# Hand-placed activation table loads, and one group of transposes moved, in the expert loop of an fp32 trunk kernel

## The chip, the core and the metric

One core of a Trainium2 chip runs the whole program. The metric is device time in microseconds (us); the kernel before took 1955.29 us (median of three runs, 1954.01 to 1959.0). Engines: TensorE (PE; its weight loads PEld), VectorE (DVE), ScalarE (ACT), GpSimd (POOL), SyncE (SP).

## The reference

A two-layer backbone over 256 context and 256 latent tokens of width 1024. Each layer: modulated RMSNorm, one input projection into a gated linear recurrence (4 heads of 128) and a pooling group, an output projection, a gated residual; then a feed-forward part: dense SwiGLU in layer 0, and in layer 1, for the latent tokens, SwiGLU of the top 2 of 8 experts:

```python
def moe_swiglu(h, w_router, wg, wu, wd):
    ...
    top_logits, top_idx = lax.top_k(logits, TOP_K)
    top_w = jax.nn.softmax(top_logits, axis=-1)
    combine = jnp.einsum('blk,blke->ble', top_w, jax.nn.one_hot(top_idx, N_EXPERTS, dtype=jnp.float32))
    out = jnp.zeros(h.shape, jnp.float32)
    for e in range(N_EXPERTS):
        out = out + combine[..., e:e + 1] * swiglu(h, wg[e], wu[e], wd[e]).astype(jnp.float32)
```

An expert has 1024 x 3584 gate and up weights and 3584 x 1024 down weights, in fp32. The output is the latent stream after a last RMSNorm.

## The kernel before, in words

**Split matmuls.** Every fp32 operand is split in two: a high part in fp32r (ScalarE, ACT.Copy) and a low part, the rest (VectorE, subtract). A product is three matmuls: high x high, high x low, low x high. So each weight passes ScalarE (w_hi), then VectorE (w_lo), then TensorE.

**Weight stream.** SyncE loads units of 128 x 2048 (1 MB) into a ring (line 444 in the expert loop). A unit is used in two half units; each is split into one of NS = 4 slots of w_hi and w_lo. mhi on ScalarE (line 542) may write the slot of half unit s + 4 when TensorE has used half unit s; mlo on VectorE (line 808, in the helper tt) follows it.

**The expert loop.** All tokens of an expert fit one block of 128 slots (a second pass is there for the case that they don't). An expert is 84 half units in the order of MOE_ORDER: the 3584 hidden columns in FC = 7 chunks of 512; gate and up of a chunk ("g", "u", two units each), and after them the down products ("d") of the chunk before; the down products of the last chunk (6) close the expert. What ScalarE and VectorE do besides the weights is fixed by M_EVENTS: after the half unit with that number, and ahead of its own mhi or mlo for s + 4, an engine does the listed events. "gate": Silu of the gate bank into msil (ScalarE, line 764). "up": msil times the up bank into mh (VectorE). TensorE transposes mh (hidden_tr, line 1728, four transposes into bank 4 or 5). "ht": ScalarE copies the high part out (line 767), VectorE makes the low part (u_lo, line 808). "gather": the same for the next expert's token rows, which rows_tr (line 1687, eight transposes into banks 2 and 3) has transposed (ScalarE line 752). After half unit 83 ScalarE copies the expert's result rows out (line 779), and GpSimd stores them by an indirect DMA. GpSimd collects the stored rows during the last expert (line 1299).

For the chunks 0 to 5 the transposes stand ahead of the first up unit of the next chunk. For chunk 6 they stand after all down products of chunk 5, ahead of rows_tr and of chunk 6's own down products (lines 1753 to 1756).

**Activation functions.** ScalarE uses Exp, Silu, Sqrt and Sigmoid, beside Copy, Identity and Square. The kernel before does not say when their tables are loaded: the tool chain puts a load (ACT_TABLE_LOAD) ahead of an activation whose table may not be there, 29 in one execution. The loads stand at lines 575, 576, 556 (three), 598, 617, 623 (two), 695 (two), 717 and 740, and in the loop at 542 and 764, once per expert each.

Of the kernel before, what the change touches and what calls it, by code (L numbers as in the profile page):

```python
# [132 lines left out]
def bass_hybrid_trunk(nc, xt, cb_in, vecs, ada_p, ada_t, ws, wp_rows, rw_rows, ms, cf32, masks, out):  # L133
# [8 lines left out]
    with st:  # L142
# [134 lines left out]
        for n_, (kind, c_, b_) in enumerate(MOE_ORDER):  # L277
            if b_ == 1 and n_ > 3:
                ev = M_EVENTS.setdefault(2 * n_ + 1, [])
                if kind == "g":  # L280
                    ev += [("gate", c_), ("ht", c_ - 1)]
                elif kind == "u":
                    ev += [("up", c_)]
                elif c_ == FC - 2:
                    ev += [("ht", FC - 1), ("gather", 0)]

        B = [st.enter_context(nc.psum_tensor(f"bank{i}", [128, 512], f32)) for i in range(8)]

# [229 lines left out]
        def _(act):  # L518
# [48 lines left out]
            def modulated(n, l, w):  # L567

                for kt in range(KT):
                    mod_hi(n, l, w, kt)  # L570


            act.wait_ge(ones_ready, 4)
            act.wait_ge(d_ready, 1)
            nc.scalar.activation(lbt[:, 0:2, :], lbt[:, 0:2, :], ACT.Exp).then_inc(e_ready, 1)
            nc.scalar.activation(c_col[:], vec[:, V_C:V_C + 2 * KT].rearrange("p (s k) -> p k s", s=2),
                                 ACT.Silu).then_inc(silu_ready, 1)
            act.wait_ge(c_in, 16)
            for s_ in range(2):
                nc.scalar.activation(c_b[:, s_, :], c_b[:, s_, :], ACT.Silu).then_inc(silu_ready, 1)  # L580
            for kt in range(KT):
                square(0, 0, kt)

            def first():

                root(0, 0)
                his(1)
                act.wait_ge(bcast_mm, 1)
                nc.scalar.activation(rs_b, B[6][:], ACT.Copy).then_inc(rs_ready, 1)
                for kt in range(KT):  # L590
                    if kt < ADA_PE:
                        act.wait_ge(shift_ready, 1)
                    mod_hi(0, 0, 0, kt)
                    his(1)
                his(2)
                for hh in range(HEADS):
                    act.wait_ge(first_mm, hh + 1)
                    nc.scalar.activation(heads_view(f_t[0], hh, 0), B[2 + hh][:].rearrange("p (c n) -> p c n", c=NCH),
                                         ACT.Sigmoid).then_inc(proj_ev[0], 1)
                for hh in range(HEADS):  # L600
                    if hh < HEADS - 1:
                        act.wait_ge(first_mm, HEADS + hh + 1)
                    else:
                        act.wait_ge(sub_used, KT)
                    nc.scalar.activation(heads_view(q_t, hh, 0), SB[hh][:].rearrange("p (c n) -> p c n", n=128),
                                         ACT.Copy, scale=HD ** -0.5).then_inc(proj_ev[0], 1)
                his(1)
# [22 lines left out]
            def mixer(l):  # L630
                n, c0 = MIX[l], c0s[l]
                if l:
                    root(n, 0)
                    his(LAST_F)
                    modulated(n, l, 0)

                def proj(kind):
                    for hh in range(HEADS):
                        mixer_proj(l, kind, hh, S0[f"{kind}{l}"] + hh)

                def token_major(name, dst, chunks, ev, ks_):

                    for k in ks_:
                        act.wait_ge(sub_used, S0[name] + k + 1)
                        if k == 3:
                            for c in chunks:
                                nc.scalar.activation(dst[:, c, :], B[2 + c][:], ACT.Copy).then_inc(ev, 1)
                        his(1)

                if l:  # L650
                    proj("f0")
                    proj("q")
                else:
                    first()
                token_major(f"i{l}", v_t, range(NCH), i_ev, range(4))
                proj("f1")

                def keys_tm(d):

                    for g in range(3):  # L660
                        c = order[d][g]
                        act.wait_ge(kst_tr[l][d], g + 1)
                        nc.scalar.activation(ks[:, c * 512:(c + 1) * 512], SB[g][:], ACT.Copy).then_inc(kst_ev[l][d], 1)

                def pool_out(g):

                    act.wait_ge(pool_mm, 4 * l + g + 1)
                    nc.scalar.activation(u_hi[:, 4 + g, c0:], B[2 + g][:, c0:], ACT.Copy,
                                         scale=vec[:, V_PSC + 4 * l + g:V_PSC + 4 * l + g + 1]).then_inc(pool_hi, 1)

                keys_tm(0)
                token_major(f"pv{l}", pv, outs_ch[l], pv_ev[l], range(2))
                for n_, c in enumerate(outs_ch[l]):
                    act.wait_ge(o_mm[l][0], n_ + 1)
                    nc.scalar.activation(o_t[:, :, c * 128:(c + 1) * 128],
                                         SB[c][:].rearrange("p (h n) -> p h n", h=HEADS),
                                         ACT.Copy).then_inc(o_ev[l][0], 1)
                token_major(f"pv{l}", pv, outs_ch[l], pv_ev[l], range(2, 4))
                proj("g")
                for g in range(4):  # L680
                    act.wait_ge(diff_mm[l], g + 1)
                    nc.scalar.activation(diff[:, g, c0:], B[2 + g][:, c0:], ACT.Copy).then_inc(diff_ev, 1)
                pool_out(0)
                pool_out(1)
                keys_tm(1)
                pool_out(2)
                pool_out(3)
                his(NS)

                act.wait_ge(o_ev[l][1], len(outs_ch[l]))  # L690
                for hh in range(HEADS):
                    nc.scalar.activation(sq_o[:, hh, c0:], o_t[:, hh, c0:], ACT.Square).then_inc(osq, 1)
                act.wait_ge(oms, HEADS * l + HEADS)
                per_head = lambda ap: ap.rearrange("p (h c) -> p h c", h=HEADS)[:, :, c0 // 128:]
                nc.scalar.activation(per_head(stat[:]), per_head(B[6][:, 0:HEADS * NCH]), ACT.Sqrt,
                                     bias=eps_t[:]).then_inc(orstd, 1)
                for hh in range(HEADS):
                    act.wait_ge(a_f, HEADS * l + hh + 1)
                    nc.scalar.activation(u_hi[:, hh, c0:], a32[:, hh, c0:], ACT.Copy).then_inc(a_hi, 1)
                base = S0[f"wo{l}"]  # L700
                for j in range(8):
                    act.wait_ge(sub_used, base + j + 1)
                    if l and j >= NS:
                        mhi(j - NS)
                    his(1)
                    square(FFN[l], c0, j)

            mixer(0)
            root(FFN[0], 0)
            modulated(FFN[0], 0, 1)  # L710

            for i in range(FFN_IT):
                for b in range(2):
# [3 lines left out]
                    nc.scalar.activation(sil[:, b, :], B[2 * b][:], ACT.Silu).then_inc(sil_ready, 1)  # L717
                    his(2)

            for f in range(22):  # L720
                act.wait_ge(hid_ready, f + 1)
                act.wait_ge(sub_used, S0["down"] + max(0, f - KT + 1))
                nc.scalar.activation(u_hi[:, f % KT, :], hid[:, f, :], ACT.Copy).then_inc(hs_hi, 1)
                if f >= KT:
                    his(1)
# [4 lines left out]
                square(MIX[1], 0, kt)  # L730
            mixer(1)
            root(FFN[1], CTX)
            for kt in range(KT):
                act.wait_ge(hn_ready, KT * FFN[1] + kt + 1)
                nc.scalar.activation(v32[:, kt, :], v32[:, kt, :], ACT.Identity,
                                     bias=mod[:, 1, 3 * KT + kt, 1:2]).then_inc(uh_ready, 1)


            act.wait_ge(rt_in, 1)
            nc.scalar.activation(r_e, r_d, ACT.Exp).then_inc(e_ready, 1)  # L740
            for g in range(4):
                act.wait_ge(vtok_tr, g + 1)
                nc.scalar.activation(vtok[:, g // 2, (g % 2) * 512:(g % 2 + 1) * 512], B[2 + g][:], ACT.Copy).then_inc(vtok_ev, 1)
# [37 lines left out]
                        mhi(s + NS, it)  # L781
            for nb in range(2):
                nc.scalar.activation(y_hi[:, 512 * nb:512 * (nb + 1)], B[6 + nb][:], ACT.Copy, scale=w_slot).then_inc(y_h, 1)
            for kt in range(KT):
                square(4, CTX, kt)
            root(4, CTX)
# [560 lines left out]
        def _(pe):  # L1347
# [371 lines left out]
            with pe.Fori(0, npass) as ps:  # L1719
                with pe.Fori(0, NE) as e:  # L1720
# [12 lines left out]
                    for n, (kind, c, b) in enumerate(MOE_ORDER):  # L1733
# [16 lines left out]
                            ins.then_inc(s_tr, 1)  # L1750
                        if b == 0 and kind == "d" and c == 0:
                            pe.wait_ge(s_ev, it + 2)
                        if b == 0 and kind == "d":
                            if c == FC - 1:
                                hidden_tr(c)
                                rows_tr(it + 1)
                            pe.wait_ge(ht_l, it * FC + (c + 1))
                        for half in range(2):
# [155 lines left out]
```

## Time and profile before

| | |
|---|---|
| median of three runs | 1955.29 us |
| the profiled execution | 1955.67 us |
| its span in the trace | 1953.9 us |
| busy share: TensorE, VectorE, ScalarE, GpSimd | 94%, 80%, 55%, 5% |
| mean granted clock of TensorE | 0.975 |
| DMA | 495.55 MB, mean 254 GB/s |
| expert loop | about 951 to 1931 us of the span |

The profile is one execution. A line of the timeline gives start, duration, engine, source line, operation, output and inputs, and in brackets the engine's idle time ahead of it with what ended it. Merged lines (x3) give the whole stretch. Line 808 is a helper: the tiles tell which operation it is. A matmul is shown longer than the distance to the next, because matmuls overlap.

### The profile page before, as it was taken

The numbers are of one execution on the slowest core, as the hardware profiler recorded it, in microseconds if no ns is written. First come the engines' busy times: TensorE is split into PE (matmuls) and PEld (weight loads), VectorE is DVE, ScalarE is ACT, GpSimd is POOL, SyncE is SP. The second block draws the span as 40 slices with busy tenths as digits, with TensorE's granted clock in tenths as the row PEclk, the third lists the DMA queues.
The fourth block names the chain that finished last, engine by engine and source line by source line (L and its number), as shares of the span: only waits on it lengthen the run. The fifth ranks groups of instructions, "written<-read, shape, count | busy, mean of one in ns | idle before, by whom it ended". The sixth has DMA issues, their size and how long they took to land.

```text
span 1953.9 us, 25627 instructions
## 1 busy us (share of the span) xinstructions
PE 1846.2 (94%) x8932; PEld 1542.8 (79%) x8932; DVE 1561.2 (80%) x1884; ACT 1079.1 (55%) x1252; POOL 96.5 (5%) x133
## 2 busy tenths in 40 slices
PE   5899988899999989998999999999999999999997
PEld 4688877788887878897788787887878878788775
DVE  7985778767677746566699898998989989899896
ACT  3312132322223233224587888878888788887875
POOL 0000002000000010001000000000000000000100
PEclk9999999899999999999799999999999999999998
DMA  7421233355554423126499999999999999999993
GB/s 307 171 97 67 91 140 119 111 191 196 202 185 172 157 81 108 65 78 252 163 386 365 368 374 355 386 363 371 370 359 385 363 369 375 357 381 368 382 383 135
DMA packets 76384, 495.55 MB, mean 254 GB/s; under 512 B 8608, under 2 KB 8864, under 8 KB 22688
## 3 DMA queue, kind: packets, MB, share of 16 engines
q1 hardware_dynamic: 61488, 439.65, 58.5%
q0 software_dynamic: 14832, 55.06, 8.0%
q8 instruction: 40, 0.66, 0.1%
q14 instruction: 24, 0.20, 0.0%
HBM read 486.80 MB, written 7.86 MB: 253 GB/s over the span
## 4 chain that ended last, share of the span: by engine, by line
PE 83%; DVE 8%; issue 3%; ACT 3%; DMA 1%; POOL 1%; ACTq 0%; DVEq 0%; SPq 0%; POOLq 0%
PE bank L1356 19%; PE bank L1358 19%; PE bank L1357 18%; PE bank L1767 5%; PE bank L1770 5%; PE bank L1768 5%; PE bank L1498 4%; DVE w_lo L799 1%; DVE spill L881 1%; PE bank L1728 1%; ACT w_hi L542 1%; DVE arena L808 1%; DVE arena L881 1%; DVE w_lo L808 1%; PE bank L1364 1%
## 5 line engine op out<-in xcount | busy, mean ns | idle before, releaser
L808 DVE TENSOR_TENSOR w_lo<-raw,w_hi 128x1024 fp32r<-128x1024 f32 x452 | 547.5, 1232 | 74.3 <-ACT w_hi L542 57.2
L542 ACT ACTIVATE w_hi<-raw 128x1024 fp32r<-128x1024 f32 x452 | 473.2, 1062 | 99.3 <-PE bank L1358 77.0
L1356 PE MATMUL bank<-w_hi,u_hi 128*128 128x512 f32 x1008 | 403.2, 400 | 12.1 <-DVE w_lo L808 8.9
L1358 PE MATMUL bank<-w_hi,u_lo 128*128 128x512 f32 x1008 | 394.0, 391 | 0.0
L1357 PE MATMUL bank<-w_lo,u_hi 128*128 128x512 f32 x1008 | 393.1, 390 | 0.0
L1356 PE MATMUL bank<-u_hi,w_hi 128*128 128x512 f32 (+1 forms) x912 | 349.4, 383 | 28.1 <-DVE w_lo L799 15.4
L1357 PE MATMUL bank<-u_lo,w_hi 128*128 128x512 f32 (+1 forms) x912 | 344.9, 378 | 0.0
L1358 PE MATMUL bank<-u_hi,w_lo 128*128 128x512 f32 (+1 forms) x912 | 344.5, 378 | 0.0
L808 DVE TENSOR_TENSOR w_lo<-arena,w_hi 128x1024 fp32r<-128x1024 f32 x224 | 271.5, 1222 | 11.8
L542 ACT ACTIVATE w_hi<-arena 128x1024 fp32r<-128x1024 f32 x224 | 236.1, 1061 | 54.7 <-PE bank L1770 54.7
L529 ACT ACTIVATE w_hi<-raw 128x1024 fp32r<-128x1024 f32 x130 | 136.2, 1055 | 198.0 <-PE bank L1358 176.4
L799 DVE TENSOR_TENSOR w_lo<-raw,w_hi 128x1024 fp32r<-128x1024 f32 x130 | 158.3, 1223 | 101.0 <-ACT w_hi L529 100.9
L1356 PEld LDWEIGHTS bank<-w_hi,u_hi 128*128 128x128 f32 x1008 | 189.9, 188 | 56.3 <-DVE w_lo L808 16.0
L1356 PEld LDWEIGHTS bank<-u_hi,w_hi 128*128 128x128 f32 x912 | 174.1, 191 | 67.3 <-issue 24.9
L1358 PEld LDWEIGHTS bank<-w_hi,u_lo 128*128 128x128 f32 x1008 | 189.6, 188 | 41.1
L1357 PEld LDWEIGHTS bank<-w_lo,u_hi 128*128 128x128 f32 x1008 | 190.2, 189 | 36.4
L1358 PEld LDWEIGHTS bank<-u_hi,w_lo 128*128 128x128 f32 x912 | 173.8, 191 | 31.9
L1357 PEld LDWEIGHTS bank<-u_lo,w_hi 128*128 128x128 f32 x912 | 174.3, 191 | 30.8 <-issue 0.2
L1767 PE MATMUL bank<-w_hi,u_hi 128*128 128x512 f32 x448 | 175.3, 391 | 5.0 <-DVE u_lo L808 5.0
L1768 PE MATMUL bank<-w_lo,u_hi 128*128 128x512 f32 x448 | 174.4, 389 | 0.0
L1770 PE MATMUL bank<-w_hi,u_lo 128*128 128x512 f32 x448 | 138.0, 389 | 0.0
L808 DVE TENSOR_TENSOR arena<-arena 128x1024 f32<-128x1024 f32 (+7 forms) x106 | 85.3, 849 | 62.7 <-PE bank L1498 55.7
(182 smaller groups left out, 1705.4 us busy)
## 6 DMA issues: line engine op xcount, KB each, us to landing
raw<-in_ms SPq DMA_DIRECT2D x226, 1024.0 KB, 7.1
arena<-in_ms SPq DMA_DIRECT2D x112, 1024.0 KB, 7.1
raw<-in_ws SPq DMA_DIRECT2D x68, 1024.0 KB, 4.9
raw<-in_ada_t POOLq DMA_DIRECT2D x72, 512.0 KB, 3.8
arena<-in_ada_t SPq DMA_DIRECT2D x6, 1024.0 KB, 20.8
arena<-in_ada_t POOLq DMA_DIRECT2D x8, 512.0 KB, 6.4
h<-in_xt SPq DMA_DIRECT2D x2, 1024.0 KB, 9.0
y_rows<-arena POOLq DMA_DIRECT2D x4, 512.0 KB, 8.2
```

The lines of the kernel that those rows point to most:

```text
L529: nc.scalar.activation(shaped(w_hi[:, j % NS, :], strided), half_of(raw[:, u % NR, :], half, strided), ACT.Copy).then_inc(hi_done, 1)
L542: nc.scalar.activation(w_hi[:, (S0["moe"] + s) % NS, :], half_of(m_slot(n % NRM), s % 2, 0), ACT.Copy).then_inc(hi_done, 1)
L799: nc.vector.tensor_tensor(shaped(w_lo[:, j % NS, :], strided), half_of(raw[:, u % NR, :], half, strided), shaped(w_hi[:, j % NS, :], strid ...
L808: return nc.vector.tensor_tensor(out, a, b, op)
L881: ins = nc.vector.tensor_tensor_reduce(spent, ada_buf(n), c_b[:, s_, :], 1.0, vec[:, b0:b0 + 1], ALU.mult, ALU.add, mod[:, l, blk, s_:s_ + 1])
L1356: mm(out, lh, rh, start=start, stop=False)
L1357: mm(out, lh, rl, start=False, stop=False)
L1358: return mm(out, ll, rh, start=False, stop=stop)
L1498: ins = mm(SB[2 * (L % 2) + g][:, t * 64:(t + 1) * 64], ks[:, ti * 128:(ti + 1) * 128], seg(qp, ti, 1, m, qh), start=True, stop=True)
L1767: mm(B[6 + nb][:], lh, wh[:, cc], start=first, stop=False)
L1768: mm(B[6 + nb][:], lh, wl[:, cc], start=False, stop=False)
L1770: ins = mm(B[6 + nb][:], ll, wh[:, nb * 512:(nb + 1) * 512], start=False, stop=final)
```

## The change

Table loads are written out (14 calls are executed, none of them in the expert loop), and the transposes of chunk 6 stand between the two units of chunk 5's down products; the events move with them.

```diff
                 elif c_ == FC - 2:
-                    ev += [("ht", FC - 1), ("gather", 0)]
+                    ev += [("gather", 0)]
+                    M_EVENTS.setdefault(2 * n_, []).append(("ht", FC - 1))
...
+            table = nc.scalar.preload_act_table
+            table(ACT.Exp)
             act.wait_ge(ones_ready, 4)
             act.wait_ge(d_ready, 1)
             nc.scalar.activation(lbt[:, 0:2, :], lbt[:, 0:2, :], ACT.Exp).then_inc(e_ready, 1)
+            table(ACT.Silu)
             nc.scalar.activation(c_col[:], vec[:, V_C:V_C + 2 * KT].rearrange("p (s k) -> p k s", s=2),
                                  ACT.Silu).then_inc(silu_ready, 1)
...
+            table(ACT.Sqrt)
             for kt in range(KT):
                 square(0, 0, kt)
...
                 nc.scalar.activation(rs_b, B[6][:], ACT.Copy).then_inc(rs_ready, 1)
+                table(ACT.Sigmoid)
...
                     modulated(n, l, 0)
+                    table(ACT.Sigmoid)
...
+                table(ACT.Silu)
                 keys_tm(0)
...
                 proj("g")
+                table(ACT.Sqrt)
...
             modulated(FFN[0], 0, 1)
+            table(ACT.Silu)
...
+            table(ACT.Sqrt)
             for f in range(22):
                 act.wait_ge(hid_ready, f + 1)
...
             root(FFN[1], CTX)
+            table(ACT.Exp)
...
             nc.scalar.activation(r_e, r_d, ACT.Exp).then_inc(e_ready, 1)
+            table(ACT.Silu)
...
+            table(ACT.Sqrt)
             for kt in range(KT):
                 square(4, CTX, kt)
             root(4, CTX)
...
                         if b == 0 and kind == "d" and c == 0:
                             pe.wait_ge(s_ev, it + 2)
+                        if b == 1 and kind == "d" and c == FC - 2:
+                            hidden_tr(FC - 1)
                         if b == 0 and kind == "d":
                             if c == FC - 1:
-                                hidden_tr(c)
                                 rows_tr(it + 1)
                             pe.wait_ge(ht_l, it * FC + (c + 1))
```

## Rows read from the trace of the kernel before

**Rows 1.** The page: TensorE's busy time, and the chain that ended last, by engine.
```profile
PE 1846.2 (94%) x8932; PEld 1542.8 (79%) x8932; DVE 1561.2 (80%) x1884; ACT 1079.1 (55%) x1252; POOL 96.5 (5%) x133
...
PE 83%; DVE 8%; issue 3%; ACT 3%; DMA 1%; POOL 1%; ACTq 0%; DVEq 0%; SPq 0%; POOLq 0%
```
**Rows 2.** Windows: one pass; us, busy by engine, granted clock, DMA share, GB/s.
```profile
1072.69:1194.76 122.07, 120.45 (x552) 99.14 (x551) 110.83 (x106) 99.84 (x107) 1.95 (x2) 1.00 0.94 369
```
**Rows 3.** TensorE's waits, 950 to 1930 us (total, times, longest); table loads (busy, mean ns).
```profile
PE bank L1356 <- DVE w_lo L808: 8.9, 16, 1.7
PE bank L1767 <- DVE u_lo L808: 5.0, 8, 0.6
...
L542 ACT ACT_TABLE_LOAD x8 | 10.3, 1283 | 0.1
L764 ACT ACT_TABLE_LOAD x8 | 10.3, 1283 | 0.5 <-PE bank L1358 0.4
```
**Rows 4.** Timeline, TensorE, first expert: four transposes with no wait behind them.
```profile
969.48 0.60 PE L1728 MATMUL bank<-cst,arena 128*128 128x128 f32 x4
969.83 0.48 PE L1356 MATMUL bank<-w_hi,u_hi 128*128 128x512 f32 x1
970.15 0.40 PE L1357 MATMUL bank<-w_lo,u_hi 128*128 128x512 f32 x1
```
**Rows 5.** Timeline, first expert, from chunk 6's hidden product to its down products.
```profile
1060.87 0.68 DVE L808 TENSOR_TENSOR arena<-arena,bank 128x512 f32<-128x512 f32 x1
...
1065.67 1.04 PE L1687 MATMUL bank<-cst,arena 128*128 128x128 f32 x8
...
1066.50 1.88 DVE L808 TENSOR_TENSOR u_lo<-bank,u_hi 128x512 fp32r<-128x512 f32 x3
...
1067.33 0.49 PE L1767 MATMUL bank<-w_hi,u_hi 128*128 128x512 f32 x1 [0.62 <-DVE u_lo L808]
```
**Rows 6.** Timeline, start of the second expert: ScalarE, VectorE and TensorE.
```profile
1075.50 1.28 ACT L542 ACT_TABLE_LOAD   x1
...
1076.80 2.95 ACT L542 ACTIVATE w_hi<-raw 128x1024 fp32r<-128x1024 f32 x3
...
1077.89 3.50 DVE L808 TENSOR_TENSOR w_lo<-raw,w_hi 128x1024 fp32r<-128x1024 f32 x3 [1.15 <-ACT w_hi L542]
...
1078.16 0.40 PE L1358 MATMUL bank<-w_hi,u_lo 128*128 128x512 f32 x1
1079.17 0.51 PE L1356 MATMUL bank<-w_hi,u_hi 128*128 128x512 f32 x1 [0.61 <-DVE w_lo L808]
1079.51 0.40 PE L1357 MATMUL bank<-w_lo,u_hi 128*128 128x512 f32 x1
...
1083.92 0.50 PE L1356 MATMUL bank<-w_hi,u_hi 128*128 128x512 f32 x1 [0.38 <-DVE w_lo L808]
```
**Rows 7.** Timeline, TensorE, first expert: the wait at the same place.
```profile
961.84 0.50 PE L1356 MATMUL bank<-w_hi,u_hi 128*128 128x512 f32 x1 [0.18 <-DVE w_lo L808]
```
**Rows 8.** Timeline, layer 1: ScalarE ahead of the key copies, TensorE behind them.
```profile
827.37 1.05 ACT L529 ACTIVATE w_hi<-raw 128x1024 fp32r<-128x1024 f32 x1
...
830.75 0.49 PE L1516 MATMUL bank<-arena 128*128 128x128 f32 x3
```
**Rows 9.** Layer 0: timeline, TensorE's waits; windows, 203 to 206 us.
```profile
90.78 0.50 PE L1356 MATMUL bank<-w_hi,u_hi 128*128 128x512 f32 x1 [1.23 <-ACT arena L598]
...
97.49 3.84 PE L1486 MATMUL bank<-arena 128*128 128x128 f32 x32 [0.98 <-DVE arena L808]
...
203.00:206.00 3.00, 3.00 (x11) 2.61 (x11) 1.72 (x2) 0.00 (x0) 0.00 (x0) 0.50 0.00 0
```
**Rows 10.** DMA: all queues, 1840 to 1868 us; time to landing of L444, one pass.
```profile
DMA packets 1648, 11.52 MB, mean 411 GB/s; under 512 B 178, under 2 KB 178, under 8 KB 306
...
DMA to landing us min/median/max: 5.3/6.9/8.5
```
**Rows 11.** Timeline, VectorE, last expert, while POOL adds the collected rows.
```profile
1855.21 7.68 DVE L808 TENSOR_TENSOR w_lo<-raw,w_hi 128x1024 fp32r<-128x1024 f32 x3
```

## The prediction

> **What bounds the kernel now.** I read the page first: TensorE is busy 1846 us of 1953.9 and carries 83% of the chain that ended last [rows 1]. So time can be saved only where TensorE waits, and the change's parts must each be set against a wait of TensorE. The change touches the expert loop, so I cut out one pass of it: 122.07 us, in which VectorE is busy 110.8 us and ScalarE 99.8, at the full granted clock (1.00) and 369 GB/s of weights [rows 2]. Three engines in step with little slack: whatever delays ScalarE by a microsecond can reach TensorE. Next the waits inside the loop's stretch: TensorE waited 16 times for a low part of a weight (w_lo) and 8 times for the low part of the transposed hidden values (u_lo) [rows 3]. Eight experts run, so the second wait is one per expert, the first about two. The same stretch has 16 table loads, one per expert ahead of a weight copy (L542), one ahead of the Silu (L764) [rows 3]. The timeline then shows which wait belongs to which load, and what each costs. A wait's own number is too small, as matmuls overlap; I go by starts, which stand 0.227 us apart in a steady run.
>
> **Part 1, the seam before the last down chunk.** Before, chunk 6 is transposed (L1728, four transposes) only after all down products of chunk 5, then eight transposes of the next expert's rows (L1687), and then TensorE needs the low part that VectorE makes from ScalarE's copy of the first four. Transposes start 0.11 us apart and one takes 0.27 (four take 0.60, eight 1.04), and a matmul that need not wait starts 0.02 us after the last one [rows 4, 5]. The last of the eight starts at 1065.67 + 1.04 - 0.27 = 1066.44, so the product could start at 1066.46; it starts at 1067.33 [rows 5]. Loss 0.87 us, once per expert: 8 x 0.87 = 7.0 us.
> After, the four transposes stand ahead of the second unit of chunk 5's down products, with two half units (2 x 6 x 0.227 = 2.7 us) and the eight row transposes between them and their use. The stalled run shows what copy and low part need: from 1065.67, when the fourth transpose has started, to the product at 1067.33 they took 1.7 us [rows 5], so they are there in time. What the move issues is the same: four transposes, one copy, one subtraction, no DMA. Is anything queued behind the new wait? TensorE now waits for the hidden product of chunk 6 one unit earlier. VectorE makes that product from 1060.87 to 1061.55, and TensorE comes to the new place at about 1062.3 (1065.67 less four transposes, 0.44, and thirteen matmuls, 2.95) [rows 5]: 0.7 us to spare, so it costs nothing. On ScalarE the copy stands ahead of the high part of half unit 82, which must wait for half unit 78 in any case; on VectorE the 0.7 us subtraction stands ahead of the low part of 82, which was ready by 1066.5 [rows 5], will be by about 1067, and is used two half units after 1066.46, at 1069.2. Cover remains. Two places where TensorE passes from matmuls to transposes instead of one: rows 4 show no charge for that beyond the 0.11 us each. Part 1: -7.0 us, bounds -5.5 (0.2 us of delay left per seam) and -7.0.
>
> **Part 2, the two table loads in the loop.** At an expert's start ScalarE has just copied the result rows out, is late, and then has a load from 1075.50 to 1076.78 between two weight copies [rows 6]. The next low parts start at 1077.89, and TensorE, whose last product started at 1078.16, starts the next at 1079.17 and the one after at 1079.51 [rows 6]. Undisturbed this last would be 1078.16 + 2 x 0.227 = 1078.61: loss 0.90, that is the shown wait of 0.61 plus 0.29. The second load, before the Silu, leads to the wait of 0.38 at 1083.92 [rows 6], by the same addition 0.67. The first expert has no late ScalarE behind it and only the second stall, shown as 0.18 [rows 7], so 0.47. Sum: 7 x 0.90 + 7 x 0.67 + 0.47 = 11.5 us.
> Does all of it come back? Without the load the next high part can start where the load does, 1075.5, and ends near 1076.5. VectorE's low parts run 1.17 us apart (three in 3.50) [rows 6]; the one before begins as the load does, when its high part is done, so the wanted one starts near 1076.7 and ends near 1077.9; TensorE wants it at 1078.39, its weights 0.2 us earlier. Margin 0.3 us: just enough. What is late next is VectorE's chain itself. For the Silu the margin is wider: 1.28 us saved against 0.67. I take the whole 11.5; bounds 5 (the first stall half stays) and 11.5. The granted clock is 1.00 throughout the loop at 2.4 GHz, so nothing of it comes or goes there [rows 2].
>
> **Part 3, the loads placed by hand elsewhere.** Fourteen loads remain, against 13 outside the loop before, now at the end of the preceding phase. Most stand where ScalarE idled. The one that worries me is ahead of the key copies in layer 1: there ScalarE goes from a weight copy (827.37, 1.05 us) straight on to the three copies [rows 8], so 1.28 us more moves the end of the first copy (0.6 us) to 830.3; TensorE takes it up at 830.75 [rows 8]. It costs nothing by 0.4 us. In layer 0 the load ahead of the first Sigmoids goes away, which made TensorE wait 1.23 us, but the next product waits 0.98 for VectorE anyway [rows 9], and VectorE does not start sooner; TensorE only waits later. Gain 0, bounds +1.2 and 0 us of saving. The granted clock falls to 0.50 (1.2 GHz) in some spells between the large stages, as from 203 to 206 us [rows 9]; a spell of 6 us more or less there is 3 us, which I keep in the range.
> The Trainium skill (ScalarE: Activation LUTs, What ACT_TABLE_LOAD costs) speaks against such bare loads: every switch costs about 2.66 us, a drain of 1.38 added to the load. Here the next instruction follows the load with no such gap (1075.50 + 1.28, next copy at 1076.80), so I use 1.28. By the page's figure the load in layer 1 would hold TensorE up by an estimated 1 us and another before the dense down products 0.5, and the sum would be 1.5 us smaller.
>
> **Sum.** 7.0 + 11.5 = 18.5 us; with the second decimals 6.96 + 6.30 + 4.69 + 0.47 = 18.4. The profiled execution took 1955.67 us (its span 1953.9 and 1.8 around it); it becomes 1937.3. The median shown is 0.4 below that execution, so I say 1936.9 us, 0.94% faster. What a measurement of this kernel can tell from no change is about 0.3%, 5.9 us.
>
> **Rivals.**
> *A, the forecast*, 0.79, own range 1933.5 to 1941.
> *B, only half of it comes back.* The margin of 0.3 us at the expert's start is thin, and the loop's branch or VectorE's chain may eat it, so that the stall after the result copies stays: 7 x 0.90 = 6.3 us less, 1943.2 us. For it: VectorE is busy 91% of the pass. Against: with no load it has 1.4 us less idle time to make up. 0.07.
> *C, the weights don't come faster.* The loop draws 369 GB/s [rows 2]. If that were the supply's limit, every saved wait would turn into a wait of ScalarE for a DMA and the loop's time would stay: 1955.3 us. Against: in one stretch of the last expert the same queues moved 411 GB/s on average [rows 10], and 45.0 MB per pass (369 x 122.07) at that rate take 110 us, 10 us less than the 119.8 I forecast for a pass; and a unit lands within 8.5 us of its issue [rows 10], while its slot is refilled some 13 us before use (five units of 2.7 us). 0.05. The Trainium skill (DMA: Bandwidth & Descriptors, Specifications) gives a limit of about 358 GB/s from memory for one core; by it this rival would decide, with no gain in the loop. The trace disagrees: 369 over a whole pass and 411 in that stretch are both above it.
> *D, the change doesn't do what it says:* the loop still holds its loads, because the tool chain puts them in by itself. Only Part 1 acts: 1955.3 - 7.0 = 1948.3 us. Against: the Copy and Identity that surround the Silus run in this kernel under every table already. 0.06.
> *E, slower.* The place is the new wait of TensorE for chunk 6's hidden product, with two half units of down products held behind it. It costs nothing while VectorE is less than 0.7 us later than now. Where POOL works at the same time, VectorE takes 7.68 us for three low parts instead of 3.50 [rows 11], 4.2 us late. Were it that late at every expert, TensorE would stand 3.5 us there, less the 2.3 us saved per expert (18.4 / 8): +1.2 x 8, about 1965 us. It decides from a lateness of 3.0 us on. Against: POOL does that work in one expert only, at another place of the pass. 0.03.
>
> **How the numbers follow.** Time: that of A. Range 1933 to 1944: below, A's 1936.9 less the bounds of the Sigmoid wait (1.2) and of stalls that shift in the last expert and in the clock (2.5); above, it takes in B at 1943.2. Left out are C, D and E and the edges of A, together some 0.17. Faster by over 0.3% (below 1949.4): A, B and D, 0.92. Within: C, 0.05. Slower: E, 0.03.
>
> **What would show it.** A pass of 119.7 us instead of 122.07; no table load among L542 and L764; TensorE's waits for w_lo in the loop down from 16 to one or two, those of the last expert; the wait of L1767 for u_lo gone; the four transposes 2.7 us ahead of the eight. No wait of ScalarE for in_ms in the loop. I am wrong if a wait remains at the fifth half unit of each expert (B), if ScalarE waits for a DMA (C), or if the moved L1728 shows a wait for VectorE (E).

## The result, and the profile after

The changed kernel takes 1936.62 us (median of four runs, 1932.62 to 1938.92) where the kernel before took 1954.65 beside it (four runs). The ratio is 0.9897, with a 95% interval of 0.988 to 0.9914: some 20 us faster, between 17 and 23. The forecast was 1936.9, in a range of 1933 to 1944. The profiled execution is the fastest of the four: 1932.62 us, span 1930.8.

In the changed kernel the three matmuls of a product stand at lines 1370 to 1372, those of the down products at 1782 to 1785, the transposes of the hidden values at 1742, of the next rows at 1701; the high parts at 543, the low parts at 822, Silu at 777. One pass, from one expert's row transposes to the next one's, by windows (columns as in rows 2):

```profile
1061.36:1180.92 119.56, 119.56 (x552) 99.27 (x551) 110.83 (x106) 97.21 (x104) 1.96 (x2) 1.00 0.96 376
```
TensorE is busy 119.56 us of 119.56: nothing is left to wait for in a pass. It was 120.45 of 122.07 [rows 2]; the forecast was 119.7. ScalarE is 2.6 us less busy, its two loads. The waits that are left in the loop, of TensorE and (the last two lines) of ScalarE for its weight copies (view of 945 to 1930 us; its other waits of TensorE lie behind the loop):

```profile
PE bank L1370 <- DVE w_lo L822: 1.7, 1, 1.7
PE bank L1370 <- DVE u_lo L822: 1.5, 1, 1.5
...
ACT w_hi L543 <- PE bank L1372: 80.8, 246, 2.6
ACT w_hi L543 <- PE bank L1785: 58.6, 200, 0.3
```
Of 16 waits for w_lo one is left, in the last expert, and the eight ahead of the down products [rows 3] are gone. The 1.5 us stand at the loop's very start. ScalarE waits for TensorE to free its slots and never for a DMA, though the weights come at 376 GB/s and not 369.

The seam in the first expert, by the timeline (in the file of the changed kernel):

```profile
1056.52 0.68 DVE L822 TENSOR_TENSOR arena<-arena,bank 128x512 f32<-128x512 f32 x1
...
1058.17 0.60 PE L1742 MATMUL bank<-cst,arena 128*128 128x128 f32 x4
...
1059.34 0.58 ACT L780 ACTIVATE u_hi<-bank 128x512 fp32r<-128x512 f32 x1
...
1060.60 0.68 DVE L822 TENSOR_TENSOR u_lo<-bank,u_hi 128x512 fp32r<-128x512 f32 x1
...
1061.36 1.03 PE L1701 MATMUL bank<-cst,arena 128*128 128x128 f32 x8
...
1062.15 0.48 PE L1782 MATMUL bank<-w_hi,u_hi 128*128 128x512 f32 x1
```
The four transposes stand 3.2 us ahead of the eight. The low part, begun at 1060.60, is ready at 1061.28, and the product starts at 1062.15, 0.79 us after the eight begin and without a wait; before it was 1.66 us after them [rows 5]. The difference is the 0.87 us of Part 1. The hidden product ends at 1057.20, 0.97 us before TensorE comes for it.

The start of the second expert, with TensorE's first product of the fifth half unit:

```profile
1068.06 1.27 ACT L792 ACTIVATE arena<-bank,arena 128x512 f32<-128x512 f32 x2 [0.45 <-PE bank L1785]
1069.21 3.90 ACT L543 ACTIVATE w_hi<-raw 128x1024 fp32r<-128x1024 f32 x4
...
1070.31 5.92 DVE L822 TENSOR_TENSOR w_lo<-raw,w_hi 128x1024 fp32r<-128x1024 f32 x5 [1.44 <-ACT w_hi L543]
...
1073.14 0.39 PE L1370 MATMUL bank<-w_hi,u_hi 128*128 128x512 f32 x1
...
1073.42 0.60 ACT L777 ACTIVATE arena<-bank 128x512 f32<-128x512 f32 x1 [0.31 <-PE bank L1372]
```
Four weight copies in a row and no load; VectorE still idles 1.44 us behind the result copies, but then has five low parts in one stretch, and TensorE shows no wait: the low part for the fifth half unit is ready 0.48 us before TensorE starts on it. The Silu follows with no load either.

The loop as a whole, from the last gather's transposes to the scatter's start: 979.6 us before, 960.7 after, 18.9 less; the forecast was 18.4. Of the rest of the 23.1 us between the two spans (1953.9 and 1930.8), 3.9 us lie ahead of the loop and 0.3 behind it.

### The profile page after: what moved, and what is told of

It is laid out like the page before. It is cut to its first block, busy times and chain, and to the rows that moved or that the text cites. A ratio compares the mean times of both kernels' runs of the same rounds, so it can differ in the third digit from the quotient of the medians.

```text
span 1930.8 us, 25612 instructions
## 1 busy us (share of the span) xinstructions
PE 1834.2 (95%) x8932; PEld 1540.2 (80%) x8932; DVE 1560.4 (81%) x1884; ACT 1059.8 (55%) x1237; POOL 96.3 (5%) x133
## 4 chain that ended last, share of the span: by engine, by line
PE 87%; DVE 8%; issue 2%; DMA 1%; ACT 1%; POOL 1%; DVEq 0%; SPq 0%; ACTq 0%; POOLq 0%
PE bank L1370 20%; PE bank L1372 20%; PE bank L1371 20%; PE bank L1785 5%; PE bank L1782 5%; PE bank L1783 5%; PE bank L1512 4%; DVE w_lo L813 1%; DVE spill L895 1%; PE bank L1742 1%; DVE arena L822 1%; DVE arena L895 1%; DVE raw L895 1%; PE bank L1378 1%; PE bank L1540 1%
```

## The experiments

**Each part alone.** Edit of the first: the changed kernel without the moved transposes, so with its table loads alone.

```diff
-                    ev += [("gather", 0)]
-                    M_EVENTS.setdefault(2 * n_, []).append(("ht", FC - 1))
+                    ev += [("ht", FC - 1), ("gather", 0)]
...
-                        if b == 1 and kind == "d" and c == FC - 2:
-                            hidden_tr(FC - 1)
...
+                                hidden_tr(c)
```


> The table loads by hand alone, transposes of chunk 6 back in their old place. Additive theory: the two stalls at an expert's start go (0.90 and 0.67 us per pass), the seam's 0.87 us stays: a pass of 120.5 us, TensorE waits 8 times 0.6 us for u_lo and once for w_lo, whole kernel 11.5 us (0.6%) below the kernel before. Rival (shared lateness): with ScalarE early, the seam's copy comes early as well and most of the whole gain is here: a pass below 119.9 us, 16 to 19 us gained.

Measured: ratio to the kernel before 0.9941 [0.9923, 0.9959]; the loop 967.5 us, 12.1 less than before; a pass 120.43 us, 0.87 more than with both parts. What TensorE waited for, 955 to 1900 us:

```profile
PE bank L1780 <- DVE u_lo L821: 4.3, 7, 0.6
PE bank L1369 <- DVE w_lo L821: 1.7, 1, 1.7
```
The waits for u_lo stay, seven in this window, the others go.

The second: the changed kernel without its table() calls, so that the tool chain places them again and the transposes alone are moved (two of the lines shown).

```diff
-            table = nc.scalar.preload_act_table
-            table(ACT.Exp)
...
-            table(ACT.Silu)
```


> The moved transposes alone, table loads left to the tool chain (16 in the loop). Additive theory: a pass of 121.2 us, no wait for u_lo ahead of the last down chunk, the 16 waits for w_lo unchanged (0.6 and 0.4 us shown), whole kernel 7.0 us (0.36%) below the kernel before. Rival (the wait only moves): the time won at the seam is lost again at the expert's start, where ScalarE is late anyway: first wait 1.4 instead of 0.6 us, a pass of 122.0, no gain.

Measured: ratio 0.9969 [0.9959, 0.998]; the loop 972.4 us, 7.2 less than before; a pass 121.18. TensorE's waits:

```profile
PE bank L1357 <- DVE w_lo L809: 8.9, 16, 1.7
```
and the table loads, by groups of instructions:

```profile
L543 ACT ACT_TABLE_LOAD x8 | 10.3, 1283 | 0.1
L765 ACT ACT_TABLE_LOAD x8 | 10.3, 1283 | 0.5 <-PE bank L1359 0.4
```
The parts add up: 12.1 + 7.2 = 19.3 us of the loop, against 18.9 together.

**The loads back by hand.** Are those two loads per expert the cause, or does something else about hand-placed tables gain the time?

```diff
+                        if s == 0:
+                            table(ACT.Exp)
...
+                                if c == 0:
+                                    table(ACT.Silu)
```


> The changed kernel with two loads written into the loop at about the places that the tool chain used (at the expert's start, and ahead of the first gate's waits). All loads outside the loop stay where the change put them. Theory that the loop's loads carry the whole second part: a pass of 121.1 us, 11 to 12 us slower than the changed kernel, waits for w_lo back at 15 or 16. Rival (the loads placed outside the loop carry some of it): a pass below 120.6 us.

Measured: ratio to the kernel before 0.9968 [0.9954, 0.9983]; the loop 972.1 us, 11.4 more than the changed kernel; a pass 121.18, as with the second edit above. TensorE's waits for w_lo are back (view of 955 to 1930 us):

```profile
PE bank L1374 <- DVE w_lo L826: 8.6, 15, 1.7
```
With loads by hand outside the loop and in it, the loop is within 0.3 us of the one with the tool chain's loads (972.4), and so are the ratios (0.9968 and 0.9969). So Part 2 is these sixteen loads, and no gain from the others shows.

**Each load alone.** The prediction charged them separately, 0.90 and 0.67 us.

```diff
+                        if s == 0:
+                            table(ACT.Silu)
```


> The changed kernel with a load of Silu's table once per expert, between the third-slot weight copy of half unit 0 and the next one, where the tool chain had put it before. Rows-of-before theory (each load is charged what it exceeds its local slack by, and the two are separate): 0.90 us per expert for seven experts, some 6.3 us in all, pass 120.45 us instead of 119.56, about seven waits of TensorE for w_lo, one per expert, none at the Silu. Rival (the two loads only hurt together, since one uses up the slack and the other makes the wait): under 2 us, pass within 0.3 us of 119.56. The run with both loads gave 11.4 us back in the loop.

Measured: ratio to the kernel before 0.9949 [0.9934, 0.9964]; the loop 967.2 us, 6.5 more than the changed kernel; a pass 120.51, 0.95 more. The start of the second expert:

```profile
1076.18 1.28 ACT L774 ACT_TABLE_LOAD   x1
...
1078.56 4.63 DVE L824 TENSOR_TENSOR w_lo<-raw,w_hi 128x1024 fp32r<-128x1024 f32 x4 [1.15 <-ACT w_hi L543]
...
1079.84 0.50 PE L1372 MATMUL bank<-w_hi,u_hi 128*128 128x512 f32 x1 [0.65 <-DVE w_lo L824]
...
1080.33 0.58 ACT L779 ACTIVATE arena<-bank 128x512 f32<-128x512 f32 x1
```
The first wait of rows 6, at the fifth half unit, stands there alone, and none follows behind the Silu. Then the other:

```diff
+                                if c == 0:
+                                    table(ACT.Silu)
```


> The changed kernel with a load of Silu's table once per expert, only ahead of chunk 0's Silu. Theory of separate charges: 0.67 us per expert for seven experts and 0.47 for the first, some 5.2 us, or 0.47 for each (3.8 us) if ScalarE has caught up by then as in the first expert; waits of TensorE for w_lo once per expert at the eleventh half unit. Rival (loads hurt only together): under 2 us.

Measured: ratio 0.9922 [0.9897, 0.9947]; the loop 962.1 us, only 1.4 more; a pass 119.77, 0.21 more.

```profile
1077.33 1.28 ACT L776 ACT_TABLE_LOAD   x1
1077.38 0.40 PE L1372 MATMUL bank<-w_hi,u_hi 128*128 128x512 f32 x1
...
1078.63 0.60 ACT L779 ACTIVATE arena<-bank 128x512 f32<-128x512 f32 x1
...
1080.20 1.22 DVE L824 TENSOR_TENSOR w_lo<-raw,w_hi 128x1024 fp32r<-128x1024 f32 x1 [1.07 <-ACT w_hi L543]
...
1081.48 0.50 PE L1372 MATMUL bank<-w_hi,u_hi 128*128 128x512 f32 x1
1081.82 0.39 PE L1373 MATMUL bank<-w_lo,u_hi 128*128 128x512 f32 x1
```
Here the load takes 1.28 us of ScalarE and VectorE idles 1.07 us for it, but TensorE only misses one beat by 0.11 us (1081.48 to 1081.82, not 0.227), at the eighth half unit; the rest of the 0.21 us lies in distances a little over 0.227. The separate charges fall: per pass the loads cost 0.95 and 0.21 alone and 1.62 together (121.18 - 119.56). Behind the first load the second costs 0.67, which is what the trace of before showed.

Why does the second load cost more behind the first? The run with both, at the same place:

```profile
1079.80 0.51 PE L1374 MATMUL bank<-w_hi,u_hi 128*128 128x512 f32 x1 [0.61 <-DVE w_lo L826]
...
1080.41 1.28 ACT L778 ACT_TABLE_LOAD   x1
1081.70 0.60 ACT L781 ACTIVATE arena<-bank 128x512 f32<-128x512 f32 x1
```
Count from TensorE's first product of the fifth half unit. The Silu starts 0.28 us behind it without loads (1073.42 less 1073.14), 1.25 us with the second load alone, 0.49 with the first alone and 1.90 with both. So the second load delays the Silu, and the weight copies behind it, by 0.97 us alone and by 1.41 behind the first. Alone, part of its 1.28 us falls into the 0.31 us that ScalarE idles ahead of the Silu anyway, until the gate bank is ready; with the first load ScalarE is late and has no such idle time. The low part for the eighth half unit is ready 0.99 us ahead of TensorE without loads, and 0.86 us ahead with the first alone. A delay of 0.97 us is just covered by 0.99; one of 1.41 exceeds 0.86 by 0.55, an estimate near the 0.67 measured.

**Is there more supply (rival C)?** The expert loop without the third matmul of every product, so that TensorE has a third less to do; the weights and the other engines' work stay.

```diff
-                                    mm(B[6 + nb][:], lh, wl[:, cc], start=False, stop=False)
-                                for nb in range(2):
-                                    ins = mm(B[6 + nb][:], ll, wh[:, nb * 512:(nb + 1) * 512], start=False, stop=final)
+                                    ins = mm(B[6 + nb][:], lh, wl[:, cc], start=False, stop=final)
...
-                                    ins = mm3(bank[:], xg_hi[:, kt, :], xg_lo[:, kt, :], wh[:, kk * 512:(kk + 1) * 512],
-                                              wl[:, kk * 512:(kk + 1) * 512], kt == 0, kt == KT - 1)
+                                    mm(bank[:], xg_hi[:, kt, :], wh[:, kk * 512:(kk + 1) * 512], start=kt == 0, stop=False)
+                                    ins = mm(bank[:], xg_hi[:, kt, :], wl[:, kk * 512:(kk + 1) * 512], start=False, stop=kt == KT - 1)
```


> The changed kernel without the third product (low half of the activations times high half of the weights) of every split matmul in the expert loop: TensorE's work there falls by a third, to about 80 us per pass; the weights loaded and the work of ScalarE and VectorE stay. Forecast's view (supply has room): VectorE's chain bounds the pass, about 112 us, 45 MB per pass at over 395 GB/s, and ScalarE hardly waits for a DMA. Rival C (369 to 376 GB/s is the supply's limit): the pass stays at 119 to 120 us and ScalarE waits for the weight DMA in most half units. In between, a limit near 385 GB/s: 117 us with waits for the DMA.

Measured: 1835.39 us (one run); a pass 106.8 us. Six passes, by windows:

```profile
1048.09:1688.54 640.45, 583.28 (x2294) 374.49 (x2292) 637.40 (x631) 559.85 (x625) 31.43 (x12) 1.00 1.01 422
```
and what ScalarE waited for in them, for its weight copies:

```profile
ACT w_hi L543 <- DMA raw<-in_ms: 26.5, 56, 0.8
ACT w_hi L543 <- DMA arena<-in_ms: 25.7, 50, 1.2
```
Over 640 us the queues bring 422 GB/s, so 376 is not their limit and rival C falls. VectorE is busy 637.4 of 640.5 us and waited only 1.7 us of it for ScalarE: it is the next bound, 13 us below the changed kernel's pass. The supply has little left there too: the DMA share is 1.01, and ScalarE waits 52 us for a DMA. What it could bring beyond 422 GB/s is open.

**How late may VectorE be (rival E)?** Three more multiplications on VectorE, their results unused, ahead of chunk 6's hidden product.

```diff
+                                for k in range(3 * (c == FC - 1)):
+                                    tt(spill[:, k // 2, k % 2 * 512:k % 2 * 512 + 512], msil, B[1][:], ALU.mult)
```


> The changed kernel with three more multiplications of 128x512 on VectorE (0.68 us each, 2.05 us in all, results unused) ahead of chunk 6's hidden product: the size test of rival E. TensorE's new place for the four transposes has 0.7 us to spare by the forecast, so it should wait about 1.3 us there for VectorE, and the pass is longer by about 1.3 us, 10 us over eight experts (more, up to 2.05 per pass, if VectorE's lateness reaches the low parts too). Rival: the margin is wider than 2 us, since VectorE without its table-load waits runs ahead: no wait and no change. If the margin is nearly none: 2 us, 16 us in all.

Measured: 1947.25 us (one run); the loop 969.3 us, 8.5 more; a pass 120.63, 1.07 more. First expert:

```profile
1062.35 1.88 DVE L822 TENSOR_TENSOR spill<-arena,bank 128x512 bf16<-128x512 f32 x3
1064.14 0.68 DVE L822 TENSOR_TENSOR arena<-arena,bank 128x512 f32<-128x512 f32 x1
...
1064.88 0.66 PE L1744 MATMUL bank<-cst,arena 128*128 128x128 f32 x4 [0.73 <-DVE arena L822]
```
The product is 1.8 us later (it starts at 1064.14, behind three operations from 1062.35) and TensorE waits for it, as rival E has it. The lateness less the cost of a pass, 1.8 - 1.07, leaves 0.7 us of room; the start times of the changed kernel, above, give 0.97. The mechanism is there; its cause, a late VectorE, is not.

**A bare load at the key copies (Part 3).** Two more loads behind the one in layer 1.

```diff
                 table(ACT.Silu)
+                if l:
+                    table(ACT.Exp)
+                    table(ACT.Silu)
                 keys_tm(0)
```


> The changed kernel with two more table loads behind the one ahead of layer 1's key copies (Exp, then Silu again). In the changed kernel's trace the load there runs from 824.84 to 826.12, the first key copy ends at 826.73, and TensorE takes it up at 827.13 without a wait: 0.4 us to spare, as forecast. Theory (a load costs its 1.28 us and nothing around it): ScalarE is 2.57 us later, TensorE waits 2.57 - 0.4 = 2.1 to 2.2 us for the first key copy, the end of the stage moves by as much. By the Trainium skill's figure (ScalarE: Activation LUTs, What ACT_TABLE_LOAD costs; 2.66 us per switch), the two would hold ScalarE up by 5.3 us and TensorE by an estimated 4.9 us.

First the same place in the changed kernel:

```profile
824.84 1.28 ACT L678 ACT_TABLE_LOAD   x1
...
826.13 1.58 ACT L670 ACTIVATE arena<-bank 128x512 f32<-128x512 f32 x3
...
827.13 2.84 PE L1530 MATMUL bank<-arena 128*128 128x128 f32 x24
...
829.72 0.48 PE L1370 MATMUL bank<-w_hi,u_hi 128*128 128x512 f32 x1
```
and with two loads more:

```profile
828.44 1.28 ACT L678 ACT_TABLE_LOAD   x1
829.73 1.28 ACT L680 ACT_TABLE_LOAD   x1
831.01 1.28 ACT L681 ACT_TABLE_LOAD   x1
832.31 1.57 ACT L670 ACTIVATE arena<-bank 128x512 f32<-128x512 f32 x3
...
832.96 4.44 PE L1533 MATMUL bank<-arena 128*128 128x128 f32 x24 [2.04 <-ACT arena L670]
```
The wait is 2.04 us where 2.1 was expected: a load costs 1.28 us here and nothing around it, and the plain change has its 0.4 us to spare (826.73 to 827.13). The Trainium skill (ScalarE: Activation LUTs, What ACT_TABLE_LOAD costs) has about 2.66 us per switch, which would have made it an estimated 4.9; the trace disagrees. But the wait is not all. The windows behind it, in this kernel:

```profile
830.00:833.00 3.00, 0.96 (x5) 0.45 (x4) 0.00 (x0) 2.98 (x4) 0.00 (x0) 1.00 0.77 235
833.00:837.40 4.40, 4.40 (x25) 4.40 (x26) 1.81 (x5) 1.82 (x3) 0.00 (x0) 0.63 0.19 78
```
After the wait the granted clock falls to 0.63 on average, and the 24 small matmuls until the next projection take 4.09 us (832.96 to 837.05), not 2.59 (827.13 to 829.72). From the first load to that projection it is 8.61 us and not 4.88: 3.7 us for 2.57 us of loads.

**A shorter wait ahead of the dense down products.** In the changed kernel TensorE waits for a low part in layer 0, as before the change, and then runs at half clock, by its timeline:

```profile
596.58 0.76 PE L1370 MATMUL bank<-u_hi,w_hi 128*128 128x512 f32 x1 [4.71 <-DVE u_lo L822]
597.14 0.63 PE L1371 MATMUL bank<-u_lo,w_hi 128*128 128x512 f32 x1
597.57 0.63 PE L1372 MATMUL bank<-u_hi,w_lo 128*128 128x512 f32 x1
```
 The run leaves out of VectorE's way, until that low part is made, its last share of the modulation work (ada), and moves the load of Sqrt from ahead of the high parts to ahead of the squares.

```diff
-            table(ACT.Sqrt)
             for f in range(22):
...
+            table(ACT.Sqrt)
             for kt in range(KT):
                 square(MIX[1], 0, kt)
...
-                    ada(2)
+                    if 2 * i + b < 2 * FFN_IT - 1:
+                        ada(2)
```


> An attempt at a faster version: the changed kernel with VectorE's last pair of modulation reductions of the dense layer left for the down phase (which has 14 places for 12), and the Sqrt table loaded after the down copies. In the changed kernel TensorE waits 4.7 us for VectorE between the dense gate/up and down products, and its first ten down products then run at half clock (0.43 us apart). Theory: two reduction pairs of 2.4 us less ahead of the last hidden product, so the wait falls to 2.3 us or less and with it up to 2 us at half clock: 2.4 to 4.4 us below the changed kernel. Rival: the reductions are missed later, as the second modulation of layer 1 or the weights of the down phase wait for VectorE: no gain.

Measured: ratio to the kernel before 0.9894 [0.9876, 0.9911], where the changed kernel has 0.9897: no difference. The wait in this kernel:

```profile
599.16 0.76 PE L1371 MATMUL bank<-u_hi,w_hi 128*128 128x512 f32 x1 [3.16 <-DVE u_lo L822]
599.73 0.63 PE L1372 MATMUL bank<-u_lo,w_hi 128*128 128x512 f32 x1
```
It is 1.55 us shorter, where at least 2.4 was expected. But then twelve distances between starts are 0.43 us (599.73 to 604.85) and not 0.227, where the changed kernel has eight (597.14 to 600.55). By windows the granted clock was 0.50 from 593.9 to 600.7 us in the changed kernel and 0.51 from 598.2 to 605.1 us in this one: both stretches begin 2.0 to 2.2 us into the wait and are equally long, but 2.7 us of the first fall into the wait and only 0.9 us of the second. So four times 0.2 us go back to the clock. The 0.75 us left do not reach the loop either: from the start of the last gate and up product to the loop's start it is 354.95 us here, and 354.73 and 354.98 in two traces of the changed kernel (the second is below). Between 723 and 735 us this run has 10.2 us at half clock, where the first trace of the changed kernel has 6.8 us. The run with two more loads at the key copies, whose edit acts later, has 10.2 us there as well, so chance can do it. The expected gain did not show.

**Both kernels once more,** for a second trace each, with no edit.

> The changed kernel once more, unchanged, for a second trace: which of the differences between the first two traces belong to the program. The loop should take 960.7 us again within 0.5 (program). The part before the loop was 3.9 us shorter than in the kernel before's trace (946.2 against 950.1 us at the gather's last transposes), with TensorE at 1.2 GHz from 203 to 208 us in the one and at 2.4 GHz in the other. If that came by chance, this trace may start its loop anywhere from 946 to 953 us; if the hand-placed loads brought it, it starts at 946 to 947 again.

> The kernel before once more, for a second trace. Loop 979.6 us within 0.5. Start of the loop at 950.1 us again and half clock at 203 to 208 us, if these belong to the program; anywhere from 946 to 954 if by chance.

Measured: the loop 960.7 and 979.7 us, to 0.1 the same as in the first traces. Its start moved: 951.9 us for the changed kernel (first 946.2), 946.5 for the kernel before (first 950.1). From 203 to 206 us, by windows, the second trace of the changed kernel:

```profile
203.00:206.00 3.00, 3.00 (x19) 3.00 (x18) 0.00 (x0) 0.00 (x0) 0.00 (x0) 0.59 0.00 0
```
and that of the kernel before:

```profile
203.00:206.00 3.00, 3.00 (x16) 2.51 (x16) 2.69 (x3) 0.00 (x0) 0.00 (x0) 1.00 0.00 0
```
Half clock has changed sides [rows 9 had 0.50 for the kernel before]. So the 3.9 us between the first two traces ahead of the loop are chance. The view that the hand-placed loads brought them falls. The first trace of the changed kernel and the second of the kernel before, both at full clock at 203 us, differ by 19.6 us in their spans (1930.8 and 1950.4), of which 0.3 us lie ahead of the loop, 19.0 in it and 0.3 behind it. By the second traces the spans differ by 13.9 us (1950.4 and 1936.5), by the first by 23.1, and the loop by 19 in both.

## Why the prediction was right

**What bounds the kernel:** TensorE, and time only where it waits. Right: the waits of rows 3 went, and TensorE's busy time in a pass fills it. The pass by the prediction's own terms is 122.07 - 0.87 - 1.57 = 119.6 us; it says 119.7, and 119.8 at rival C.

**Part 1,** 0.87 us a seam: 0.87 (120.43 less 119.56), 7.2 us in the loop for 7.0. Right, as was that the new wait is not late; the room there was said to be 0.7 us and is 0.7 to 0.97.

**Part 2,** 0.90 + 0.67 = 1.57 us a pass and 11.5 in all. Measured 1.64 (122.07 less 120.43) and 12.1; 1.62 and 11.4 with the loads put back. The sum and the places are right, and the margin at the fifth half unit, 0.3 us by the forecast, was 0.48: no wait stayed. Its split is wrong as a price list. The 0.67 us is the second load's cost only behind the first; alone it costs 0.21, as ScalarE's idle time ahead of the Silu and the lead of 0.99 us behind it cover the rest. It did no harm since both went, but half a change, forecast from the same rows, would have missed: taking away the first load alone is worth 1.41 us a pass (121.18 less 119.77), not 0.90, and the second alone 0.67 (121.18 less 120.51).

**Part 3,** nothing elsewhere. The key copies have their 0.4 us. In layer 0 the Sigmoid's wait is gone and the next one has grown in its place, in the changed kernel's timeline:

```profile
97.44 0.82 PE L1500 MATMUL bank<-arena 128*128 128x128 f32 x5 [2.51 <-DVE arena L822]
```
2.51 us for 0.98, and the start at 97.44 for 97.49 [rows 9]: gain 0.05, as taken. The 3 us kept for the clock were too few for a single execution: the loop started at 946.2 to 953.2 us over the eleven traces with no other edit ahead of the loop than the table loads, and the profiled 1932.62 lies 4.7 below the 1937.3 forecast for it. The medians even that out.

**The sum,** 18.4 us: 18.9 in the loop, 18.0 between the medians beside each other, 20 by the ratio. Rivals B, D and E did not come, C falls with the 422 GB/s. The Trainium skill (DMA: Bandwidth & Descriptors, Specifications) gives about 358 GB/s from memory for one core, as half of what a memory stack brings for two. Taken as a limit, as the prediction took it, C would have decided; the 376 GB/s of a pass and the 422 over six are above it, with one core running.

## What to carry to other kernels

Here the automatic table loads stood in the loop, twice per expert, in the queue of the engine that feeds the bound one: list the loads by line, and if one table serves the loop, load it once ahead. Price a stall by the starts of the bound engine's instructions, but only as a set: two delays close behind each other share idle time and lead, so one of them taken away may bring more than its own wait (here 1.41 for 0.90) and, put in alone, cost less (0.21 for 0.67). And compare stages, not spans: the loop repeated to 0.1 us while the part ahead of it moved by 7.

## What was not expected of the hardware

The granted clock answers to a stall. Behind a wait of 2.04 us it averaged 0.63 for 4.4 us, behind one of 3.16 us twelve products, and behind one of 4.71 us eight, came 0.43 us apart, nearly twice the 0.227 of full clock (the windows have 0.50 and 1.00 for its two levels, 1.2 and 2.4 GHz). The shorter wait of the last two had more slow products behind it, because less of the spell fell into the wait. The length varies with the wait unchanged: in the other traces a wait of 4.71 us at this place had five to nine such distances behind it. Why it varies is open, and so is why the one at 203 us comes in some executions of a kernel and not in others.
